# Up-projections of a two-layer decoder step: seven block products in place of eight, in chunks of 4, 6, 6 and 6 tiles

**Profiler page.** The page is one execution under the profiler, slowest core; times in us unless marked ns, Lnnn a source line. Parts: engine busy times, 40 slices in busy tenths (PEclk is TensorE's granted clock), DMA queues, the critical chain, the costliest instruction groups (busy, mean ns, idle before and its releaser), DMA issues.

```text
span 2410.7 us, 42074 instructions
## 1 busy us (share of the span) xinstructions
PE 2322.7 (96%) x18402; PEld 2195.1 (91%) x18402; DVE 984.0 (41%) x1643; ACT 770.0 (32%) x1069; POOL 160.9 (7%) x133
## 2 busy tenths in 40 slices
PE   5999999999999999999999999999799899999998
PEld 4999999989899999999999999999644499999998
DVE  5222232487652322327452322327466553222325
ACT  4221212367442121225442122125444533212122
POOL 0100000000011010000001000010000101001010
PEclk9999999999999999999999999999899999999999
DMA  8332343212332433332533434224599532222221
GB/s 344 154 122 97 153 157 136 89 48 97 140 146 83 158 120 108 140 140 72 218 139 110 158 140 157 72 75 161 195 363 417 205 139 82 88 88 82 78 78 66
DMA packets 64554, 338.38 MB, mean 140 GB/s; under 512 B 8051, under 2 KB 12275, under 8 KB 34931
## 3 DMA queue, kind: packets, MB, share of 16 engines
q1 hardware_dynamic: 61426, 330.97, 36.3%
q10 hardware_dynamic: 2944, 4.72, 0.5%
HBM read 328.44 MB, written 7.23 MB: 139 GB/s over the span
## 4 chain that ended last, share of the span: by engine, by line
PE 86%; DVE 9%; ACT 3%; issue 2%; DMA 0%; POOL 0%; ACTq 0%; DVEq 0%; SPq 0%; POOLq 0%
PE ps L506 46%; PE ps L509 23%; PE ps L518 3%; PE ps L519 3%; PE ps L520 3%; PE ps L481 2%; DVE w_lo L1406 1%; PE ps L779 1%; DVE xc L1695 1%; PE ps L811 1%; PE ps L798 1%; PE ps L745 1%; PE ps L766 1%; ACT w_hi L897 1%; PE ps L756 1%
## 5 line engine op out<-in xcount | busy, mean ns | idle before, releaser
L506 PE MATMUL ps<-hh_hi,w_hi 128*128 128x288 f32 x2912 | 816.2, 295 | 1.6 <-DVE w_lo L1406 1.6
L506 PE MATMUL ps<-hh_lo,w_hi 128*128 128x288 f32 x2912 | 816.1, 295 | 0.0
L509 PE MATMUL ps<-hh_hi,w_lo 128*128 128x288 f32 x2912 | 617.1, 292 | 0.0
L506 PEld LDWEIGHTS ps<-hh_hi,w_hi 128*128 128x128 f32 x2912 | 546.2, 188 | 5.4 <-issue 3.3
L506 PEld LDWEIGHTS ps<-hh_lo,w_hi 128*128 128x128 f32 x2912 | 546.5, 188 | 0.4
L1406 DVE TENSOR_TENSOR w_lo<-raw,w_hi 128x2048 fp32r<-128x2048 f32 x164 | 375.9, 2292 | 304.6 <-ACT w_hi L897 281.7
L509 PEld LDWEIGHTS ps<-hh_hi,w_lo 128*128 128x128 f32 x2912 | 466.5, 188 | 0.0
L506 PE MATMUL ps<-h_lo,w_hi 128*128 128x288 f32 x1536 | 430.7, 295 | 0.0
L506 PE MATMUL ps<-h_hi,w_hi 128*128 128x288 f32 x1536 | 429.9, 295 | 0.7 <-DVE x L1586 0.7
L897 ACT ACTIVATE w_hi<-raw 128x2048 fp32r<-128x2048 f32 x159 | 303.4, 1908 | 332.0 <-PE ps L509 317.8
L509 PE MATMUL ps<-h_hi,w_lo 128*128 128x288 f32 x1536 | 325.6, 292 | 0.0
(11 more groups left out here) (226 smaller groups left out, 1958.7 us busy)
## 6 DMA issues: line engine op xcount, KB each, us to landing
raw<-in_w_gu SPq DMA_DIRECT2D x88, 1024.0 KB, 4.8
ada<-in_ada_w SPq DMA_DIRECT2D x76, 1024.0 KB, 10.7
raw<-in_w_d SPq DMA_DIRECT2D x32, 1024.0 KB, 4.8
kr<-in_k_cache SPq DMA_DIRECT2D x64, 512.0 KB, 7.1
vr<-in_v_cache SPq DMA_DIRECT2D x60, 512.0 KB, 10.8
raw<-in_w_d SPq DMA_DIRECT2D x16, 768.0 KB, 4.3
raw<-in_w_in SPq DMA_DIRECT2D x8, 1024.0 KB, 5.3
raw<-in_w_kv SPq DMA_DIRECT2D x8, 1024.0 KB, 4.9
```

Of the source, the lines that this page charges most:

```text
L506: pe.matmul(ps[:, 2 * s + n, 0:TH], whi, r[:, k, TH * n:TH * n + TH], start=(k == 0 and r is rhs_hi), stop=False)
L509: mm = pe.matmul(ps[:, 2 * s + n, 0:TH], wlo, rhs_hi[:, k, TH * n:TH * n + TH], start=False, stop=(k == k_tiles - 1))
```

**Old kernel.**

| what | value |
|---|---|
| time, 3 runs | median 2413.03 us (2412.5 to 2414.21) |
| profiled execution, span of its instructions | 2410.7 us |
| PE busy | 2322.7 us, 18402 matmuls |
| DVE busy | 984.0 us |
| ACT busy | 770.0 us |
| GpSimd busy | 160.9 us |
| DMA | 338 MB, 140 GB/s |

**Task.**

```python
def modulate(x, g, shift, scale):
    return rms_norm(x, g) * (1 + scale[:, None, :]) + shift[:, None, :]

def swiglu(h, w_gu, w_d):            # w_gu (1024, 5632), w_d (2816, 1024)
    gu = h @ w_gu
    g, u = gu[..., :D_FF], gu[..., D_FF:]
    return (jax.nn.silu(g) * u) @ w_d
...
mod = (c_act @ ada_w[l] + ada_b[l]).reshape(B, N_ADA, D_MODEL)
hh = modulate(x, norm_g[l, 0], mod[:, 0], mod[:, 1])
x = x + 0.5 * mod[:, 2, None] * swiglu(hh, ffn_w_gu[l, 0], ffn_w_d[l, 0])
```

**Modification.** Chunks become 4, 6, 6 and 6 tiles. The first four units of an FFN stay as they were; the other 18 are *fast* units. The 256 output features of a unit (g, u), the 1024 of the contraction and the 576 tokens are each halved, which makes a 2 x 2 by 2 x 2 block product, and it is done with seven block products (Strassen's method in Winograd's form) in place of eight. Each has 4 k tiles, 288 columns and the same three passes.

- Weights: DVE makes four sums of 512 elements a partition (`sums_123`, `sum_4`), partly in place in `raw`; high and low parts are made of five pieces: a11, a12, a22 (512 each) and the pairs s12 and s34 (1024 each), by ACT and DVE.
- Activations: ACT writes the norm's output also as fp32 (`norm_whole`); during up units 2 and 3 and the first two down units DVE makes four block sums of it and ACT and DVE split them (`turned_sum`, `turned_hi`, `turned_low`). The blocks live in one buffer `bx` of 28 rows.
- PSUM: products 1, 3, 5 and 7 go to the unit's own bank b (0 or 2), 2 and 6 to bank 3, 4 to bank 1. ACT copies product 1 from b to bank 1 (`f_seed`), and product 2 to `p5`; DVE adds b and `p5` into bank 3 (`u4`) after product 3, and into `c22` after product 5. Gates and products are taken in halves, and DVE instead of GpSimd makes the low part of the result.
- The split of a down unit covers only the elements that its chunk has.
- Modulation weights are loaded and used in halves of a group (`ada_part`); the six groups whose burst stands at a norm keep both halves together. The two state outputs of the RG-LRU are issued by ACT's queue ahead of the out projection.

The core of the diff:

```diff
-CHUNKS = (8, 8, 6)
+CHUNKS = (4, 6, 6, 6)
 STRIP_ORDER = (0, 2, 4, 6, 1, 3, 5, 7)
 GROUP = 4
-BURST_UNITS = (3, 8, 13, 18, 23, 34, 46, 55, 61, 67, 73, 80, 88, 95, 100, 104, 122, 130)
-BURSTS = {u: g + 2 for g, u in enumerate(BURST_UNITS)}
-GROUP_LOADS = {(1 if g == 2 else 46 if g == 8 else 128 if g == 19 else BURST_UNITS[g - 3] + 4): g
-               for g in range(2, 20)}
+FIRSTS = {38: 7, 50: 8, 88: 13, 96: 14, 134: 18, 142: 19}
+PART_UNITS = {2: (2, 3), 3: (8, 12), 4: (16, 20), 5: (24, 28), 6: (31, 34), 9: (54, 58), 10: (62, 66), 11: (70, 74),
+              12: (78, 82), 15: (100, 105), 16: (110, 115), 17: (120, 126)}
+PARTS = {u: (g, half) for g, us in PART_UNITS.items() for half, u in enumerate(us)}
+TURNS = {us[1]: g for g, us in PART_UNITS.items()}
+LATE_FIRST = (50, 142)
+AT_UNIT = {38: 37, 50: 50, 88: 87, 96: 92, 134: 133, 142: 140}
+ADA_ORDER = sorted([(u, g, half) for u, (g, half) in PARTS.items()] + [(u, g, 0) for u, g in FIRSTS.items()])
+ADA_SEQ = {(g, half): n for n, (u, g, half) in enumerate(ADA_ORDER)}
+ADA_LOADS = {}
+for _n, (_u, _g, _half) in enumerate(ADA_ORDER):
+    _at = AT_UNIT[_u] if _u in FIRSTS else 1 if _n == 0 else 4 if _n == 1 else ADA_ORDER[_n - 1][0] + 3
+    assert _at not in ADA_LOADS
+    ADA_LOADS[_at] = (_g, _half)
...
+            stage("fast" if c else "up", tiles, src=w_gu[2 * layer + which], row=first)
             count["h"] += tiles
+            count["fast"] += tiles if c else 0
             first += tiles
-            src = w_d8[2 * layer + which, c] if tiles == 8 else w_d6[2 * layer + which]
+            src = w_d6[2 * layer + which, c - 1] if c else w_d4[2 * layer + which]
             down(src=src, k=tiles, sums=(c == len(CHUNKS) - 1), gate=(tile0 + 8 * chunk0 + 16, 0.5) if c == 0 else None,
-                 last=(layer == 1 and which == 1 and c == 2))
+                 last=(layer == 1 and which == 1 and c == 3), narrow=True, then_fast=(c < 3), turn_b=(c == 0))
...
+        TURNED = {"t1": 8, "t3": 20, "t2": 24, "t4": 12}
+        PRODUCT_B = (0, 8, 24, 4, 20, 16, 12)
+        PRODUCT_BANK = (None, 3, None, 1, None, 3, None)
...
+                if u - 2 in fast_of:
+                    sp.wait_ge(sems["fl_s34"], fast_of[u - 2] + 1)
+                    sp.wait_ge(sems["fl_a22"], fast_of[u - 2] + 1)
+                elif u >= 2:
+                    sp.wait_ge(sems["w_lo"], splits(u - 2) + 1 + CREDITS["w_lo"])
...
+            def fast_unit(u, f, first):
+                def product(i, fresh=False):
+                    out = ps[:, (2 if u % 2 else 0) if PRODUCT_BANK[i] is None else PRODUCT_BANK[i], 0:TH]
+                    whi, wlo = operand(w_hi, i, u), operand(w_lo, i, u)
+                    for k in range(4):
+                        high, low = bx[:, PRODUCT_B[i] + k, 0:TH], bx[:, PRODUCT_B[i] + k, TH:T]
+                        cols = slice(P * k, P * k + P)
+                        pe.matmul(out, whi[:, cols], high, start=(fresh and k == 0), stop=False,
+                                  skip_group_check=not fresh)
+                        pe.matmul(out, whi[:, cols], low, start=False, stop=False, skip_group_check=not fresh)
+                        mm = pe.matmul(out, wlo[:, cols], high, start=False, stop=(k == 3),
+                                       skip_group_check=not fresh)
+                    return mm
+                if u in PARTS:
+                    ada_part(*PARTS[u])
+                turned = 4 * (f // 18)
+                pe.wait_ge(sems["fl_a11"], f + 1)
+                if first:
+                    pe.wait_ge(sems["s0_free"], u + CREDITS["s0_free"])
+                else:
+                    pe.wait_ge(sems["s1_free"], u - 1 + CREDITS["s1_free"])
+                product(0, fresh=True).then_inc(sems["f_prod"], 1)
+                pe.wait_ge(sems["fl_s12"], f + 1)
+                if first:
+                    pe.wait_ge(sems["s1_free"], u + CREDITS["s1_free"])
+                else:
+                    pe.wait_ge(sems["s0_free"], u + CREDITS["s0_free"])
+                if f % 18 == 0:
+                    pe.wait_ge(sems["t_lo"], turned + 2)
+                product(1, fresh=True).then_inc(sems["f_prod"], 1)
+                pe.wait_ge(sems["f_seed"], f + 1)
+                product(2).then_inc(sems["f_prod"], 1)
+                pe.wait_ge(sems["fl_a12"], f + 1)
+                product(3).then_inc(sems["f_prod"], 1)
+                if u in TURNS:
+                    ada_turn(TURNS[u])
+                pe.wait_ge(sems["fl_s34"], f + 1)
+                pe.wait_ge(sems["f_u4"], f + 1)
+                if f % 18 == 0:
+                    pe.wait_ge(sems["t_lo"], turned + 4)
+                product(4).then_inc(sems["f_prod"], 1)
+                product(5).then_inc(sems["out0_full"], 1)
+                pe.wait_ge(sems["fl_a22"], f + 1)
+                pe.wait_ge(sems["f_c22"], f + 1)
+                product(6).then_inc(sems["w_done"], 1)
...
+            def norm_whole(s, n, k):
+                i = 8 * n + k
+                wide = PB if n else TH
+                act.activation(bxf[:, (20 if n else 8) + k, TH:TH + wide], ring[i % 4][:, 0:wide], ACT.Identity,
+                               bias=mods[:, s["sh"] + k, 0:1]).then_inc(sems["norm_bf"], 1)
             def norm_first(s, sums, freed):
                     elif freed:
                         act.wait_ge(sems["w_done"], s["u"] + CREDITS["w_done"])
                     norm_hi(s, 0, k)
+                    if "blocks" in s and k:
+                        norm_whole(s, 0, k - 1)
...
+                    high_s34(u0, s["fast"], True)
+                    high_a22(u0, s["fast"], True)
+                    for m in range(s["units"]):
+                        u, f, more = u0 + m, s["fast"] + m, m + 1 < s["units"]
+                        bank = 2 if u % 2 else 0
+                        if m:
+                            fast_high(m - 1)
+                        act.wait_ge(sems["f_prod"], 5 * f + 1)
+                        if m == 0:
+                            act.wait_ge(sems["s0_free"], u + CREDITS["s0_free"])
+                        act.activation(ps[:, 1, 0:TH], ps[:, bank, 0:TH], ACT.Copy).then_inc(sems["f_seed"], 1)
+                        if u in TURNS:
+                            ada_rows(TURNS[u])
+                        if more:
+                            high_a11(u + 1, f + 1, False)
+                        act.wait_ge(sems["f_prod"], 5 * f + 2)
+                        act.wait_ge(sems["s1_free"], u + CREDITS["s1_free"])
+                        act.activation(p5, ps[:, 3, 0:TH], ACT.Copy).then_inc(sems["f_p5"], 1)
+                        if more:
+                            high_a22(u + 1, f + 1, False)
+                            high_s12(u + 1, f + 1, False)
+                        act.wait_ge(sems["f_prod"], 5 * f + 4)
+                        act.activation(gate1, ps[:, 1, 0:TH], ACT.Silu).then_inc(sems["f_gate1"], 1)
+                        if more:
+                            high_a12(u + 1, f + 1, False)
+                        else:
+                            split_unit(((u + 1) // 2, u + 1), 0)
+                        act.wait_ge(sems["out0_full"], u + 1)
+                        act.activation(gate2, ps[:, 3, 0:TH], ACT.Silu).then_inc(sems["s0_free"], 1)
+                        if more:
+                            high_s34(u + 1, f + 1, False)
+                    fast_high(s["units"] - 1)
...
+                    act.wait_ge(sems["rg_conv"], NCV * KT + CREDITS["rg_conv"])
+                    act.wait_ge(sems["rg_scan"], NSC * KT + CREDITS["rg_scan"])
+                    act.dma_start(conv_out, conv_sb[:, :, :, :]).then_inc(sems["state_out"], 16)
+                    act.dma_start(h_out, h_sb[:, :, :]).then_inc(sems["state_out"], 16)
...
+            def low_s34(u, f):
+                dve.wait_ge(sems["fh_s34"], f + 1)
+                dve.tensor_tensor(operands(w_lo, 4).rearrange("p (a k c) -> p a k c", a=2, c=P), s34_of(u % 2),
+                                  operands(w_hi, 4).rearrange("p (a k c) -> p a k c", a=2, c=P).bitcast(F32),
+                                  ALU.subtract).then_inc(sems["fl_s34"], 1)
...
+            def sums_123(u, f):
+                j = u % 2
+                s1, s2 = [s12[:, 512 * i:512 * i + 512].rearrange("p (k c) -> p k c", c=P) for i in range(2)]
+                dve.wait_ge(sems[f"raw_full{j}"], 16 * (u // 2 + 1))
+                dve.tensor_tensor(s1, quarter(j, 1, 0), quarter(j, 1, 1), ALU.add).then_inc(sems["f_sum"], 1)
+                dve.wait_ge(sems["f_sum"], 4 * f + 1)
+                dve.tensor_tensor(s2, s1, quarter(j, 0, 0), ALU.subtract).then_inc(sems["f_sum"], 1)
+                dve.tensor_tensor(quarter(j, 1, 0), quarter(j, 0, 0), quarter(j, 1, 0), ALU.subtract)\
+                   .then_inc(sems["f_sum"], 1)
...
+            def sum_4(u, f):
+                j = u % 2
+                s2 = s12[:, 512:1024].rearrange("p (k c) -> p k c", c=P)
```

(46 more changed lines are left out.)

453 lines of the change are left out of this document (326 added, 127 removed).

**Forecast.** PE, busy 96% of the span, was taken as the bound, time being matmuls times spacing. 2410.7 - 113.7 + 2.4 + 3.2 + 5.8 + 0.5 = 2308.9, with 2.3 around it 2311 us; range 2290 to 2345.

**Effect.** New time over old: 0.9637, so faster.

The changed kernel takes 2326.01 us (median of 4 runs, 2323.42 to 2328.15) against 2413.47 (4 runs, 2412.5 to 2414.21): ratio 0.9637, 95% interval 0.9623 to 0.9651. The forecast was 2311 in a range of 2290 to 2345. The profiled execution has a span of 2326.4 us; the forecast for the span was 2308.9. So 84.3 us of span are gone where 101.8 were expected, and 17.5 us are to be found. By the medians it is less: 2326.01 against 2311.2, 14.8 us. In every execution the time is 1.7 to 1.9 us above the span, so the profiled execution of the kernel before (2412.5) is the fastest of its four and that of the changed kernel (2328.15) the slowest. That is 3.1 us of the spans' difference which the medians don't have.

The account below looks back on a forecast made before the run.

Parts of the forecast that it names:

- The gain (113.7 us): Fast units of the four FFNs: 864 fewer matmuls at 131.6 ns each save 113.7 us.
- so the mean holds: Fast units, four products from slot 0 and three from slot 1, keep 131.6 ns a matmul, 11.05 us a unit.
- rival B: Spacing goes by address: all projections at 133.0 ns cost 20 us (2331), at 130.1 22 less (2289); chance 0.13.
- The isolated gap: Skill's columns / 2.4 plus 2.5 ns, 122.5 ns for 288 columns: gain 105.8 us, result some 8 us higher.
- DVE and ACT hidden: Fast units: DVE's 9.8 us and ACT's 6.3 fit in 11.05, 0.9 us left at u4 and c22; cost 0.
- Rival A: DVE becomes the bound, strided quarter operations 30% longer: 1.0 us a fast unit, +75, 2386; chance 0.12.
- Entries (+2.4): At 12 entries into fast stages, 0.2 us each within bounds of 0 and 1: +2.4 us.
- GpSimd's low part (+3.2): Ahead of the first down stage PE waits 0.8 us for the last tile's h_lo, four times: +3.2 us.
- The norm (+5.8): ACT's extra norm_whole copies delay PE: +2.2 in two FFNs, +0.5 in the first, +0.9 after the kv stage.
- PE's modulation matmuls are as many, at other places: Modulation weights used in half groups: the same number of PE matmuls, no time added.
- rival C: Waits before products 5 and 7 bring back 1.2 GHz in fast units: +214 at half the matmuls, near 2630; chance 0.03.
- Rivals D and E: D: time goes into entries and norms, +25, 2336, chance 0.07; E: matmul count does not fall, near 2420, 0.01.

Follow-up runs that it names:

- the doubled product: Changed kernel with the second product of each fast unit computed twice in place: 2441.29 us, 115.3 us more than the changed kernel.
- The placement runs: Padding moved weight slots and right sides, no instruction changed: changed kernel 2321.62, 2315.78, 2317.57, 2330.51 us; kernel before 2426.9, 2412.35, 2412.97 us.
- the kernel with three low parts: Changed kernel with DVE's subtraction for the low parts of S1 and S2 done three times in each fast unit: 2410.1 us.
- these nine placements: Kernel before and changed kernel as they were (2413.0, 2326.0 us) and with buffers moved by padding: 2412.4 to 2426.9 and 2315.8 to 2330.5 us.

**Why the prediction was right, point by point.**

- **The gain (113.7 us).** Right in its mechanism: 864 matmuls are gone, and the doubled product gave 115.3 us for as many. **Mis-sized is "so the mean holds": the spacing was carried over as 0.1316.** The fast units have 0.1326, and the whole-tile units around them became slower by as much. Over all 14496 matmuls that is 12.3 us. This was rival B, priced at 20 us for all at 133.0 ns. The placement runs show about 10 us of the miss to be the place of slot 1, slot 0 and the right sides (2326.0 against 2315.8; 14 us on the kernel before alone); some 4.5 us stay on the fast units (0.1323 x 6048) in the best placements. B's other end, all at 130.1, can't be had in any placement tried: the alternating 12.49 and 12.77 of the earlier trace rows are one mean, not a good and a bad slot.
- **The isolated gap.** By the isolated gap that the Trainium skill states (TensorE: Matmul & The Clock Gate, Back-to-back issue gap), an estimate of 122.5 ns for 288 columns, the result would have been 8 us higher. No stream here is that close: the spacing is 131.7 ns at best as a mean, and down units with identical code have means from 131.7 to 133.3 by placement.
- **DVE and ACT hidden: right.** No wait in 72 fast units; DVE's slack was forecast at 0.9 us and is about 1.1. Rival A (DVE as the bound) falls: the strided quarters take 0.68 us, as the row of 512 elements had. Waits would have come with some 1.2 us more of DVE's work a unit, and then by c22's place in the queue and not by the sum.
- **Entries (+2.4): about 0.** The clean fast stages have one spacing but for a step of 0.21 us ahead of the second matmul of product 2 in their first unit, 0.08 us too long.
- **GpSimd's low part (+3.2): 2.3**, in four places, 0.7 at the longest where 0.8 was said.
- **The norm (+5.8): 4.3** by the waits: 2.17 in place of 0.64 in two FFNs (1.5 more each; 2.2 said), 0.4 in the first, and after the kv stage 1.46 and 0.27 us in place of 0.61 and 0.31, 0.8.

```profile
1187.60 0.37 PE L626 MATMUL ps<-bx,w_hi 128*128 128x288 f32 x1 [1.46 <-DVE rope_a L1968]
...
1195.03 0.40 PE L626 MATMUL ps<-bx,w_hi 128*128 128x288 f32 x1 [0.27 <-DVE w_lo L1694]
```

- **"PE's modulation matmuls are as many, at other places" (0): wrong, 3 us.** A half group with its turn makes a fast stage 69.44 us where a clean one has 66.9 (2.54), and the half before it makes a down stage of 288 40.25 in place of 38.19 (2.06): 4.60 a group. Before, a whole group made a down stage of 384 last 54.86 in place of 50.52 (4.34). Twelve groups: 12 x 0.26 = 3.1 us. Its rows, the changed kernel, down stage, fast stage and the next down stage of the first FFN:

```profile
196.57 0.29 PE L616 MATMUL ps<-hn_hi,w_hi 128*128 128x288 f32 x1
...
236.82 0.30 PE L697 MATMUL ps<-bx,w_hi 128*128 128x288 f32 x1
...
306.26 0.29 PE L616 MATMUL ps<-hn_hi,w_hi 128*128 128x288 f32 x1
```

- **Clock: right.** 1.00 in the feed-forward stretches; rival C falls. Its premise, short waits ahead of products, was not met in the changed kernel; in the kernel with three low parts it was, 60 times 1.1 us, and the granted clock there still is 1.00 (window of its first fast stage, columns as in the earlier trace rows):

```profile
128.00:197.00 69.00, 63.82 (x491) 61.69 (x490) 58.52 (x85) 31.16 (x53) 0.00 (x0) 1.00 0.32 111
```

  The Trainium skill (TensorE: Matmul & The Clock Gate, A second HAM failure mode: psum-queue depth-cycling) tells of small idles between groups that cycle through PSUM banks and make the clock swing. Here seven groups a unit that cycle through four banks kept 2.4 GHz, without idles and with these. Outside the feed-forward layers the changed kernel lost some: in the RG-LRU stage, where the kernel before has 1.00, 13 matmuls stand at the 1.2 GHz level, 0.24 us apart:

```profile
482.90:486.30 3.40, 3.40 (x17) 3.40 (x16) 3.29 (x6) 0.00 (x0) 0.00 (x0) 0.50 0.02 5
```

- **The sum.** Gain 113.7, less 12.3 (spacing), 3.1 (modulation), 2.3 (GpSimd), 4.3 (norms) is 91.7; the spans give 84.3, the medians 87.5. Of the 7.4 left in the spans, 2.5 are the stretch of q and attention (256.5 us from its first product to the out projection's, 254.0 before); kernels with the same code there measured 254.05 to 257.15, so I count this as scatter. The half-clock matmuls of the RG-LRU stage are an estimated 13 x 0.11 = 1.4 us. The last 3.5 us weren't traced; 3.1 of the 7.4 are the choice of the profiled executions, and which of these pieces they are made of isn't known.
- Rivals D and E: D's entries and norms came to 4.3, not 25; the count did fall.

**What to carry to other kernels.**

Where TensorE is the bound, count matmuls and check that what replaces them fits between two products in the queue, not only in the sum of the unit: here 1.1 us of slack hid the first extra 1.25 us and none of the second. When a change moves buffers, its effect on the spacing is a term of its own, and padding alone tells it apart: test the kernel before at the new place too. In these nine placements the slow ones have the second weight slot at an odd multiple of 128 bytes; that is a place to look first, not a rule that these runs prove. Compare spans of profiled executions only with their own times beside them: one was the fastest of its kernel, the other the slowest. A spacing that alternates between two buffers may be one mean, so don't forecast from its better half.
